# First two row tiles of each feed-forward taken through the seven products together, on a Trainium2 encoder layer

### What is the reference?

```python
def swiglu(x, w_gate, w_up, w_down):
    return (jax.nn.silu(x @ w_gate) * (x @ w_up)) @ w_down
...
h = h + FFN_RES * swiglu(rmsnorm(h, ffn1_norm[layer]), ffn1_w_gate[layer], ffn1_w_up[layer], ffn1_w_down[layer])
h = h + token_mixing(rmsnorm(h, mix_norm[layer]), w_in[layer], lb_all[layer], ...)
h = h + FFN_RES * swiglu(rmsnorm(h, ffn2_norm[layer]), ffn2_w_gate[layer], ffn2_w_up[layer], ffn2_w_down[layer])
return rmsnorm(h, final_norm)[:, N_META:]
```

### What was edited?

In each feed-forward the first two row tiles are interleaved: P2 and P1 of tile 0, P2 and P1 of tile 1, then P6, P5, P7 of both in turn, then P3 and P4 of tile 0, and of tile 1. From tile 2 on one tile follows the other, with P5 now ahead of P7; gate and up change rows of the buffer QT. P2's token operand is made before P1's. The second tile's weight sums are written over blocks of its own weights and into two rows of QT. The diagonal for the row scale lies in another buffer, and the row scale is spread after P7 of tile 1.

```diff
-ORDER = ("P1", "P2", "P6", "P7", "P5", "P3", "P4")
-NPROD = len(ORDER)
-MADE_ORDER = [(m, p) for m in range(NF) for p in ORDER]
+ORDER = ("P1", "P2", "P6", "P5", "P7", "P3", "P4")
+X_NEEDED = ("P2", "P1", "P6", "P5", "P7", "P3", "P4")
+SEQ = [(m, p) for m in (0, 1) for p in ("P2", "P1")]
+SEQ += [(m, p) for p in ("P6", "P5", "P7") for m in (0, 1)] + [(m, p) for m in (0, 1) for p in ("P3", "P4")]
+SEQ += [(m, p) for m in range(2, NF) for p in ORDER]
+SEQ_AT = {x: n for n, x in enumerate(SEQ)}
+NSEQ = len(SEQ)
+READS = {"P1": (), "P2": ("C11",), "P6": ("s16",), "P5": ("s165",), "P7": ("C22", "s167"), "P3": ("C12",), "P4": ("C21",)}
+TAKES = []
+for _m, _p in SEQ:
+    if _m < 2 and _p in ("P1", "P2"):
+        TAKES += [(_m, "C11")] * (_p == "P1")
+    else:
+        TAKES += [(_m, _r) for _r in READS[_p]]
+TAKE_AT = {x: n for n, x in enumerate(TAKES)}
 SUMS = {"P5": 0, "P6": 1, "P7": 2, "P3": 3}
 MADE = ("S1", "S2", "S3", "S4")
-TAKEN = ("C11", "s16", "s167", "C22", "s165", "C12", "C21")
-LAST_READ = {"P2": "C11", "P6": "s16", "P7": "s167", "P5": "s165", "P3": "C12", "P4": "C21"}
+SUM_AT = {x: n for n, x in enumerate([(m, s) for m in range(NF) for s in (MADE if m != 1 else ("S3", "S1", "S2", "S4"))])}
...
-X_ORDER = [(p, kk) for p in ORDER for kk in range(KH)]
+X_ORDER = [(p, kk) for p in X_NEEDED for kk in range(KH)]
...
+        DIAG = at("DIAG", [T], F32, o_raw + 16384)
+
+        def weight_block(m, name):
+
+            b = 2 * (m % 2)
+            return {"A11": AR[:, b, 0:512], "A12": AR[:, b, 512:1024],
+                    "A21": AR[:, b + 1, 0:512], "A22": AR[:, b + 1, 512:1024]}[name]
+
+        def weight_sum(m, name):
+
+            if m == 1:
+                return {"S1": weight_block(1, "A21"), "S2": QT[1][:, 1, 0:512], "S3": QT[1][:, 3, 0:512],
+                        "S4": weight_block(1, "A12")}[name]
+            return AS[:, MADE.index(name), :]
+
+        def left_operand(m, p):
+            if p in SUMS:
+                return weight_sum(m, MADE[SUMS[p]])
+            return weight_block(m, {"P1": "A11", "P2": "A12", "P4": "A22"}[p])
...
+                        if m == 3:
+                            sp.wait_ge(low_left, product_at(i, 1, "P3") + 1)
+                        else:
+                            sp.wait_ge(low_left, max(product_at(i, m - 2, p) for p in ("P1", "P2")) + 1)
+                            sp.wait_ge(sum_made, made_at(i, m - 2, "S4") + 1)
...
+                        if m >= 2 and w is w_up:
+                            sp.wait_ge(low_left, product_at(i, m - 2, "P4") + 1)
...
+                for q_, (m, p) in enumerate(SEQ):
+                    n = product_at(i, m, p)
+                    pe.wait_ge(low_left, n + 1)
+                    if q_ >= 3:
+                        m_, p_ = SEQ[q_ - 3]
+                        if p_ == "P1":
+                            pe.wait_ge(s1_copied, i * NF + m_ + 1)
+                        else:
+                            pe.wait_ge(chain_taken, taken_at(i, m_, READS[p_][-1]) + 1)
+                    slot = low_slot(i, n)
+                    for kk in range(KH):
+                        if m == 0:
+                            pe.wait_ge(x_left, i * len(X_ORDER) + X_ORDER.index((p, kk)) + 1)
+                        for w, x in ((AWH, x_high(p, kk)), (AWH, x_low(p, kk, lo)), (AWL, x_high(p, kk))):
+                            for q in range(2):
+                                first = kk == 0 and not seen.get(q)
+                                seen[q] = True
+                                mm = nc.tensor.matmul(PAIR[q_ % 3][:, q, 0:qw], w[:, slot, kk * P:(kk + 1) * P],
+                                                      x[:, q * qw:(q + 1) * qw], start=first,
+                                                      stop=kk == KH - 1 and w is AWL)
+                    mm.then_inc(product_done, 1)
+                    seen.clear()
+                    if (m, p) == (0, "P1") and i:
+                        row_sums(norm, lo)
+                    if (m, p) == (1, "P7"):
+                        spread_r(norm, lo)
...
                 def begin():
                     if i:
...
+                    else:
+                        act.wait_ge(t_free[0], 7)
+                        act.wait_ge(t_free[1], 6)
+                    for kk in range(KH):
+                        cast("P2", kk, H[:, kk + KH, lo:lo + hw], g(kk + KH))
                     for kk in range(KH):
                         cast("P1", kk, H[:, kk, lo:lo + hw], g(kk))
...
+                return {1: scaled_second, 2: p6_high, 4: p5_high, 6: p7_high, 7: p3_high, 8: p4_high}
...
                 def take_product(m, p):
 
                     q0, q1, q2, q3 = (by_bank(QT[m % 2][:, n, 0:hw]) for n in range(4))
-                    bank = PAIR[(m * NPROD + ORDER.index(p)) % 3][:, :, 0:qw]
+                    bank = PAIR[SEQ_AT[m, p] % 3][:, :, 0:qw]
                     dve.wait_ge(product_done, product_at(i, m, p) + 1)
                     if p == "P2":
                         dve.wait_ge(s1_copied, i * NF + m + 1)
                         ins = tt(q0, bank, q2, ALU.add)
                     if p == "P6":
                         ins = tt(q1, bank, q2, ALU.add)
-                    if p == "P7":
+                    if p == "P5":
                         dve.wait_ge(chain_taken, taken_at(i, m, "s16") + 1)
                         ins = tt(q2, bank, q1, ALU.add)
-                    if p == "P5":
-                        dve.wait_ge(chain_taken, taken_at(i, m, "s167") + 1)
+                    if p == "P7":
+                        dve.wait_ge(chain_taken, taken_at(i, m, "s165") + 1)
                         tt(q3, bank, q2, ALU.add).then_inc(chain_taken, 1)
                         ins = tt(q1, bank, q1, ALU.add)
                     if p == "P3":
-                        dve.wait_ge(chain_taken, taken_at(i, m, "s165") + 1)
+                        ins = tt(q2, bank, q2, ALU.add)
+                    if p == "P4":
+                        dve.wait_ge(chain_taken, taken_at(i, m, "s167") + 1)
                         ins = tt(q1, bank, q1, ALU.add)
-                    if p == "P4":
-                        ins = tt(q2, bank, q2, ALU.add)
                     ins.then_inc(chain_taken, 1)
...
                 def scale_gate(m):
                     dve.wait_ge(chain_taken, taken_at(i, m, "C12") + 1)
-                    g_ = QT[m % 2][:, 0:2, 0:hw]
+                    g_ = QT[m % 2][:, 0:4:2, 0:hw]
...
                 lo_of(0)
+                p2_low()
+                start(-1)
+                lo_of(1)
                 p1_low()
-                lo_of(1)
-                p2_low()
-                start()
-                token_sums()
-                p6_low()
-                for q, (m, p) in enumerate(made):
-                    at_ = q % NPROD
-                    if q and at_ != 1:
-                        take_product(*made[q - 1])
+                start(0)
+                for q, (m, p) in enumerate(SEQ):
+                    at_ = None if m < 2 else ORDER.index(p)
+                    m_, p_ = SEQ[q - 1]
+                    if q and m_ < 2 and p_ == "P1":
+                        take_product(m_, "P2")
+                    elif q and p_ != "P1" and (m_ >= 2 or p_ != "P2"):
+                        take_product(m_, p_)
                     lo_of(q + 2)
-                    if m and at_ == 0:
+                    if m > 2 and at_ == 0:
                         scale_gate(m - 1)
-                    if m and at_ == 1:
+                    if m > 2 and at_ == 1:
                         scale_up(m - 1)
-                    if m and at_ == 2:
+                    if m > 2 and at_ == 2:
                         make_hidden(m - 1)
-                    if m == 0:
-                        if at_ == 0:
-                            p7_low()
-                        if at_ == 1:
-                            p5_low()
-                        if at_ == 2:
-                            p3_low()
-                            if i:
-                                mean_squares(2, lo)
-                        if at_ == 3:
-                            p4_low()
-                        if at_ == 4:
-                            inverse_and_diagonals(2 * i, lo)
-                        if at_ == 6:
-                            r_back(2 * i, lo)
-                    if m + 1 < NF and at_ >= 3:
+                    if q == 0:
+                        t1_sums()
+                    if q == 1:
+                        start(1)
+                        t2_sums()
+                    if q == 2:
+                        start(2)
+                        weight_sums(i, 1, ("S3", "S1", "S2", "S4"))
+                        t4_sums()
+                    if q == 3:
+                        p6_low()
+                    if q == 4:
+                        p5_low()
+                    if q == 5:
+                        t3_sums()
+                    if q == 6:
+                        p7_low()
```

(144 more changed lines are left out.)

28 lines of the change are left out of this document (6 added, 22 removed).

### What did one profiled run look like?

One profiled execution on the slowest core, in us unless ns is written; L12 is line 12 of the kernel. 1 busy time (PEld: TensorE's weight loads), 2 busy tenths in 40 slices (PEclk: granted clock), 3 DMA queues, 4 the chain that ended last, 5 costly groups with the idle time before them and its releaser, 6 DMA issues.

```text
span 2660.0 us, 37759 instructions
## 1 busy us (share of the span) xinstructions
PE 2492.4 (94%) x15811; PEld 2375.9 (89%) x15811; DVE 1634.8 (61%) x1967; ACT 754.2 (28%) x1005; POOL 126.2 (5%) x233
## 2 busy tenths in 40 slices
PE   5999999999999999898989878959999999999998
PEld 4899999999999988787877757859999999999998
DVE  6766666665142357877878776386666666643422
ACT  6222222223132322232222323152222222322321
POOL 2000000002010000000000000100000000201000
PEclk8999999999999999999999979989999999999999
DMA  5212212217252311011011211311221222454331
GB/s 201 65 56 78 75 57 77 75 49 289 75 177 96 124 44 32 25 34 37 17 42 34 85 55 40 116 36 62 68 78 62 68 78 67 164 184 129 122 107 62
DMA packets 204581, 222.32 MB, mean 84 GB/s; under 512 B 7552, under 2 KB 182336, under 8 KB 204416
## 3 DMA queue, kind: packets, MB, share of 16 engines
q1 hardware_dynamic: 180848, 119.09, 15.1%
q0 software_dynamic: 23568, 100.81, 10.1%
HBM read 165.82 MB, written 54.05 MB: 83 GB/s over the span
## 4 chain that ended last, share of the span: by engine, by line
PE 83%; DVE 10%; issue 3%; ACT 2%; DMA 1%; DVEq 0%; POOL 0%; ACTq 0%; SPq 0%; POOLq 0%
PE PS L641 39%; PE PS L682 23%; PE PS L547 15%; PE PS L733 2%; DVE COUT L1979 1%; DMA WR<-in_ffn_w_down 1%; PE PS L738 1%; DVE BF L1868 1%; DVE BB L1868 0%; PE PS L614 0%; DVE XB L1692 0%; PE PS L765 0%; DVE AB L1866 0%; DVE WL L1404 0%; PE PS L867 0%
## 5 line engine op out<-in xcount | busy, mean ns | idle before, releaser
L641 PE MATMUL PS<-XB,AW 128*128 128x324 f32 (+1 forms) x5280 | 960.9, 312 | 45.7 <-DVE AW L1639 28.0
L641 PEld LDWEIGHTS PS<-XB,AW 128*128 128x128 f32 x5280 | 828.2, 189 | 48.3 <-DVE AW L1639 30.0
L1404 DVE TENSOR_TENSOR WL<-WR,WH 128x1024 fp32r<-128x1024 f32 (+1 forms) x135 | 153.5, 1137 | 416.6 <-ACT WH L1110 377.8
L682 PE MATMUL PS<-XB,WH 128*128 128x324 f32 (+1 forms) x2048 | 389.7, 312 | 14.9 <-DVE H L1700 9.4
L682 PEld LDWEIGHTS PS<-XB,WH 128*128 128x128 f32 x2048 | 326.1, 190 | 16.4 <-DVE H L1700 9.9
L641 PE MATMUL PS<-HR,AW 128*128 128x324 f32 (+1 forms) x1408 | 323.9, 311 | 0.0
L547 PE MATMUL PS<-XH,WH 128*128 128x512 f32 (+2 forms) x864 | 230.6, 376 | 10.8 <-issue 6.0
L641 PEld LDWEIGHTS PS<-HR,AW 128*128 128x128 f32 x1408 | 238.5, 190 | 0.0
L682 PE MATMUL PS<-XB,WL 128*128 128x324 f32 (+1 forms) x1024 | 235.8, 312 | 0.0
L1089 ACT ACTIVATE AW<-AS 128x512 fp32r<-128x512 f32 x176 | 111.3, 632 | 427.8 <-PE PS L641 427.8
L547 PE MATMUL PS<-XL,WH 128*128 128x512 f32 (+2 forms) x864 | 219.8, 363 | 0.0
(11 more groups left out here) (262 smaller groups left out, 2794.9 us busy)
## 6 DMA issues: line engine op xcount, KB each, us to landing
WR<-in_ffn_w_down SPq DMA_DIRECT2D x78, 512.0 KB, 3.5
AR<-in_ffn_w_gate SPq DMA_DIRECT2D x44, 512.0 KB, 3.9
AR<-in_ffn_w_up SPq DMA_DIRECT2D x44, 512.0 KB, 5.2
WR<-in_w_in SPq DMA_DIRECT2D x28, 512.0 KB, 3.8
hidden<-QT POOLq DMA_DIRECT2D x22, 648.0 KB, 3.2
hidden<-QT POOLq DMA_DIRECT2D x22, 640.0 KB, 3.4
XBF<-hidden POOLq DMA_DIRECT2D x32, 324.0 KB, 5.1
XBF<-hidden POOLq DMA_DIRECT2D x32, 320.0 KB, 4.9
```

The source lines that it names most:

```text
L641: mm = nc.tensor.matmul(PAIR[q_ % 3][:, q, 0:qw], w[:, slot, kk * P:(kk + 1) * P], x[:, q * qw:(q + 1) * qw], start=first, stop=kk == KH - ...
L682: mm = nc.tensor.matmul(bank[:, q, 0:qw], wt[:, slot, col:col + P], x[:, q * qw:(q + 1) * qw], start=opens, stop=last and wt is WL)
L1404: tt(WL[:, s, 0:n], WR[:, s, 0:n], WH[:, s, 0:n].bitcast(F32), ALU.subtract).then_inc(split_lo[s], 1)
```

### How long did it take before?

| | before |
|---|---|
| median of 3 runs | 2661.55 us |
| profiled execution, its own time | 2661.98 us |
| its span | 2660.0 us |
| TensorE matmul busy | 2492.4 us (94%) |
| VectorE busy | 1634.8 us (61%) |
| ScalarE busy | 754.2 us (28%) |
| chain that ended last: TensorE, VectorE | 83%, 10% |

### Did it help?

The edit saved 0.78% of the run time.

| | before | after |
|---|---|---|
| median | 2662.53 us (4 runs, 2661.48 to 2663.55) | 2641.77 us (4 runs, 2641.34 to 2642.25) |
| profiled execution, span | 2660.0 us | 2639.9 us |
| TensorE matmul busy | 2492.4 us | 2491.5 us |
| VectorE busy | 1634.8 us | 1633.9 us |

The kernel became faster by 20.8 us; the ratio is 0.9922, with a 95% interval from 0.9905 to 0.9939. Hardly any work went: TensorE and VectorE are each busy 0.9 us less. What went is waiting.

A forecast was written before the change was run, and what follows sets the result against it. The prediction took VectorE to bound the start of each feed-forward and TensorE to be full from the third tile on. It summed 18 + 3 - 4 = 17 us, giving 2644.5 us, between 2632 and 2655.

The forecast's parts named there:

- VectorE sets the pace: Start of each feed-forward: VectorE, not TensorE, is the limit, busy 45.68 of 47 us and 48.07 of 49 us.
- each feed-forward gains some 9 us by joining the second tile's work, and VectorE's slack in it, to the first's: First two tiles: if VectorE stays the limit throughout, each feed-forward ends its second tile about 9 us earlier, 18 us together.
- P2's operand first brings 3 us in the first feed-forward and little in the second: P2's four splits go into the 6.00 us wait for the residual's store: 3 us more; in the second mostly absent.
- The deduction of 4 us: Row-scale spread ahead of four products, second tile's weight sums wanted before P6, gap there nearly unchanged: minus 4 us over both.
- The fear that the order of the later tiles would cost time: Later tiles: new order costs a fraction of a microsecond each; with both queues stalling in turn, about 2668 us; slower 0.06.

### Why was the prediction right, and where it missed?

**The main cause.** At the start of each feed-forward VectorE makes and splits the token operands and is full, while TensorE waits for it. Taking the second row tile along gives TensorE products that need no new token operand, so that it comes to the row-scale spread with 10 of the first 14 products done in place of 6. With the first two tiles put one after the other again, the operand steps in the order of these products, the spread back after P3 of the first, and all else of the change kept, the kernel took 2660.94 us, 0.9999 of the time before (0.9990 to 1.0009): without the interleave and the later spread nothing is left of the 20.8 us. That kernel has a wait that the kernel before has not (4.13 and 4.64 us, for the PSUM buffer of P2), so how much the interleave alone would bring against the best order of single tiles stays open. The first 14 products end 11.1 and 9.2 us sooner than before.

**That VectorE sets the pace: right.** The trace after has it busy for 46.20 us of the last 46.30 us up to the first diagonal, and no piece of the chain that ended last lies on TensorE in that time. With four splits moved from ahead of the diagonal to behind it, the gate and up stretches of the two feed-forwards became 3.1 and 2.5 us shorter. Behind the spread TensorE runs without a gap, so VectorE was not the limit throughout, only up to there.

**That each feed-forward gains some 9 us by joining the second tile's work, and VectorE's slack in it, to the first's: right in size.** Up to the last product of the second tile VectorE's idle time fell by 8.3 and 7.1 us. Between the kernel after and that with the tiles one after the other and the early spread, the two gate and up stretches (from launch, or from the end of token mixing, to the last gate or up matmul) differ by 8.8 and 9.1 us. The stretch of 52 us that the slack was read from has 352 matmuls, where two tiles have 336, so that it was 8.6 us for each tile; that changes little. The prediction had one mechanism for it, the runs show two: with the tiles one after the other and only the spread left late, the kernel took 2653.73 us, so that, taken in this order, 5.0 and 3.9 us come from the later spread and 3.8 and 5.2 us from products that fill the wait ahead of P6. That the two add up to the slack of one tile was in part luck: the prediction had booked the spread as a cost.

**That P2's operand first brings 3 us in the first feed-forward and little in the second: right.** With P1 first again the stretches were 2.9 and 0.5 us longer (2647.30 us in all). That TensorE starts at 26.71 us in place of 33.62 us is not itself the gain, as with the tiles one after the other it started at 26.52 us and the stretch was only 1.8 us shorter than before. VectorE does P2's splits while the residual is being saved; it waited 5.13 us for that copy before, and waits 3.15 us after. Its lines before and after:

```profile
32.58 3.31 DVE L1563 SCALAR_TENSOR_TENSOR HR<-H,COL,XB 128x648 fp32r<-128x648 f32 x4 [5.13 <-DMA before<-H]
...
25.67 3.30 DVE L1595 SCALAR_TENSOR_TENSOR XB<-H,COL,XB 128x648 fp32r<-128x648 f32 x4 [0.30 <-ACT XB L1050]
...
33.26 3.31 DVE L1595 SCALAR_TENSOR_TENSOR HR<-H,COL,XB 128x648 fp32r<-128x648 f32 x4 [3.15 <-DMA before<-H]
```

**The deduction of 4 us: wrong.** The prediction held that the gap ahead of P6, the third product of the first tile, stays near its length and that the spread, now ahead of four products in place of one, costs more; no row stood behind the 4 us. Of the first 14 products the spread stood ahead of eight and now stands ahead of four: it came later, not earlier. The waits ahead of P6 fell from 9.73 and 12.51 us to 2.49 and 1.74 us; with the new waits of 4.74 and 3.29 us ahead of P1 of the second tile (for the PSUM buffer of the first product) the sums are 7.2 and 5.0 us. The waits for the row scale add up to 11.52 us before and after. Without that term the sum is 18 + 3 = 21 us, and 20.8 us were measured.

**What the prediction did not have:** TensorE's clock. In the second feed-forward 13.0 us of its idle time went, but the same 364 matmuls took 3.8 us more, at a granted clock of 0.85 in place of 0.87. No run shows that the kernel lost time by it: in the trace after, no piece of the chain that ended last lies on TensorE from 1722.65 to 1783.53 us, from the end of token mixing to the spread. The fear that the order of the later tiles would cost time did not come true: from the second tile's last product to the first down matmul it was 500.1 us before and 501.1 us after in the first feed-forward, and 494.1 and 493.7 us in the second.

The Trainium skill, page "Perfetto Trace Analysis", section "Optimization Strategy", says that where the most contended engine changes over time, "performance may be improved by interleaving those regimes". The trace agrees: a stretch with VectorE full and a tile like those in which it was busy 34.06 of 52 us were merged, and the kernel became 20.8 us faster.

### What carries over to other kernels?

Where a prologue is bound by one engine and the steady state by another, let the first steady work into the prologue; the slack that the prologue's engine has in that work was a good estimate of the gain here (some 9 us for each feed-forward; 8.8 and 9.1 us measured, a later row-scale spread included). Then read which wait comes next: with the tiles one after the other, moving a barrier-like step (the row-scale spread) from behind 6 products to behind 12 made the stretches 5.0 and 3.9 us shorter. Look, too, at which engine empties the first result buffer: new waits of 4.74 and 3.29 us stood there. An earlier first instruction is worth only what it moves on the engine that sets the pace: 7 us earlier on TensorE gave under 3 us.

### What did the runs show of the hardware?

After two short waits of the second feed-forward TensorE ran a whole product at about half its clock, not only the first matmuls. Windows after (columns as above): P2 of the first tile after an idle 4.50 us, P1 of the second tile after 3.29 us, and six products without a gap; then, from the first feed-forward, the start of P1 after an idle 2.38 us, where the clock stayed at 1.00:

```profile
1727.11:1733.35 6.24, 6.24 (x24) 6.24 (x25) 4.19 (x6) 6.24 (x10) 0.00 (x0) 0.52 0.04 15
...
1747.68:1754.10 6.42, 6.42 (x24) 6.15 (x24) 6.14 (x10) 0.63 (x1) 0.00 (x0) 0.54 0.00 0
1755.84:1776.90 21.06, 21.06 (x144) 21.06 (x144) 21.06 (x30) 13.31 (x22) 0.00 (x0) 1.00 0.00 1
...
34.30:38.14 3.84, 3.84 (x26) 3.84 (x27) 3.84 (x8) 0.38 (x2) 0.00 (x0) 1.00 1.01 390
```

At a granted clock of 1.00 (the level of 2.4 GHz) 24 matmuls take 21.06 / 6 = 3.51 us; at 0.52 and 0.54 (nearly all of it at 1.2 GHz) they took 6.24 and 6.42 us. The two products together took 5.6 us more than at the full clock. The Trainium skill, page "TensorE: Matmul & The Clock Gate", section "What's actually happening", has the two levels and says that the gate follows how busy the engine has been; the trace agrees.

That time was not lost to the kernel as far as the trace shows. TensorE waited for VectorE again behind these products (3.29 and 1.74 us), and the chain that ended last runs over VectorE there:

```profile
1743.61 3.18 DVE XEF L1598 x4
1746.80 0.74 DVE QT L1680
...
1754.89 3.01 DVE XE L1593 x4
```

So TensorE's idle time is a poor measure of a gain while another engine sets the pace: 13.0 us of it went in the second feed-forward, and its first 14 products ended 9.2 us sooner.

The same work outside the changed stretches took 1464.0 to 1470.0 us in the six profiles; what makes it vary was not looked into. That difference is as large as several of the effects here, so they are better read from their own stretches than from the time of the kernel.
